# Float32 q and k, two heads' scores in the two halves of the array's rows, in a two-layer hybrid decoder

## The chip, the cores and the metric

The kernel runs on one core of a Trainium2 chip. The metric is the device time of one execution in microseconds; the time before is 262.61 us, the median of three runs (262.25 to 262.67). A core has five engines that run side by side and wait for one another by semaphores: TensorE (PE in the profile, its weight loads PEld), VectorE (DVE), ScalarE (ACT), GpSimd (POOL) and SyncE (SP), which issues most of the transfers.

## The reference

256 positions, width 1024, two layers, everything in float32. The even layer runs a gated MLP (gMLP, which mixes positions by a causal 128 x 128 matrix) and a causal attention of 8 heads (MoBA; with 256 positions there is one key block, so it is plain causal attention); the odd layer runs 16 heads of dilated window attention. Each branch has a SiLU gate, and an output projection adds the result to the residual.

```python
def even_layer(hn, w_in, w_out, ln_g, ln_b, w_s, b_s):
    z = hn @ w_in
    u, v, g_a, q, k, vv, g_b = jnp.split(z, cuts, axis=-1)
    y_a = chunked_gmlp(u, v, ln_g, ln_b, w_s, b_s) * jax.nn.silu(g_a)
    y_b = moba_attention(q.reshape(hs), k.reshape(hs), vv.reshape(hs)).reshape(Bn, S, B_WIDTH)
    y_b = y_b * jax.nn.silu(g_b)
    return jnp.concatenate([y_a, y_b], axis=-1) @ w_out

def odd_layer(hn, w_in, w_out):
    z = hn @ w_in
    q, k, v, g = jnp.split(z, [C_WIDTH, 2 * C_WIDTH, 3 * C_WIDTH], axis=-1)
    y = dilated_mixture(q.reshape(hs), k.reshape(hs), v.reshape(hs)).reshape(Bn, S, C_WIDTH)
    return (y * jax.nn.silu(g)) @ w_out

# in the attentions, per head of 64 columns
logits = q @ k.T * dh ** -0.5        # masked
p = softmax(logits)                  # out = p @ v
# after the layers
return rms_norm(h, final_norm_g)
```

## The kernel before

The projections are products of chunks of 128 inputs. Weights come in halves (four chunks by 512 columns, 1 MB) into three raw slots; ScalarE rounds a quarter of two chunks to float32r (step `round`, L633) and VectorE keeps what is left (step `rest`, L782), so that a product is three float32r matmuls: high x high, low x high, high x low (L1018 to L1022 where the output is turned, with 256 columns, L1059 to L1061 with 512). `ITEMS` are quarters of halves in the order in which TensorE takes them, and each is cut into two half-items. A half-item is 12 matmuls of 256 columns, or 6 of 512 (3 in the output projections).

Everything else is placed between these half-items by tables: `HEADS_AT` gives for a set of heads the half-item at which the steps `scores`, `divide`, `transpose` and `values` stand (one set in the even layer, two in the odd one, eight heads each), `EVEN_AT`, `NORM_AT` and `ODD_AT` place the gMLP, norm and gating steps, `LAST_ROUND` and `LAGS` move rounds and rests. `steps()` makes one list of all this, and every engine walks the same list and does its own part of each step, in that order and never another. So a step that waits on an engine holds up all that stands behind it there.

A head's way: on TensorE `scores` (L1078 to L1080) into one of two score banks, one head a bank; on VectorE the mask and the row's minimum of minus the scaled scores (L927, L931) into one of three slots of `probs`; on ScalarE the exponential (L689); on VectorE `divide` (L937, L939); on TensorE `transpose` (turns by the identity, L970); on ScalarE the copy to `probsT` (L697); and for each four heads on TensorE `values` (L1101), whose matmuls of two heads write the two halves of the output's partitions.

For the scores q and k are split too. A head has 64 rows, so the high part of q and its low part stand above each other in 128 rows (`q_stack`), with the high part of k twice below each other (`k_twice`) and once more the low part over zeros (`k_low`). ScalarE writes the high parts (L645), VectorE the low ones (L828), GpSimd the second copies (`second_copy`, L538). In the even layer VectorE first scales q and k by the norm's factor (step `scale_heads`, L805) into `tanh`. The scores are three float32r matmuls over 128 rows: one of them computes the first tile's high and low parts side by side, and VectorE adds them with the mask (L927).

Of the kernel before, what the change touches and what calls it, by code (L numbers as in the profile page):

```python
# [20 lines left out]
P = 128  # L21
SEQ = 256
TILES = SEQ // P
D = 1024
CHUNKS = D // P
# [3 lines left out]
EVEN_HEADS = 8  # L29
ODD_HEADS = 16  # L30
HEADS_OF_SET = 8
GROUPS = 4
# [13 lines left out]
LAST_ROUND = {2: 6, 3: 7, 4: 13, 5: 10, 6: 6, 7: 9, 8: 9, 9: 12, 10: 11, 11: 17, 12: 19, 13: 19, 14: 20, 15: 16, 16: 20, 17: 22,  # L46
              18: 24, 19: 23, 20: 25, 21: 21, 22: 28, 23: 29}
LAGS = {4: 0, 5: 2, 6: 4, 7: 0, 8: 2, 9: 5, 10: 7, 11: 1, 12: 4, 13: 10, 14: 4, 15: 1}
HEADS_AT = (
# [12 lines left out]
)  # L62
EVEN_AT = (
    (6, ("gelu_inner", 3)), (8, ("gelu_outer", 3)), (11, ("layer_norm", 0)), (17, ("layer_norm", 1)),
    (21, ("mix", 0)), (21, ("mix", 1)), (23, ("gelu_inner", 5)), (25, ("gating", 0)), (24, ("gelu_outer", 5)),
    (26, ("y_pair", 0)), (28, ("mix_u", 0)), (27, ("y_pair", 1)), (33, ("mix_u", 1)), (38, ("gating", 1)),
    (45, ("y_pair", 2)), (46, ("y_pair", 3)),
)
NORM_AT = (
    (-16, ("residual", 0, 0)), (-8, ("residual", 0, 1)), (-5, ("scale", 0)), (-3, ("hidden", 0)),  # L70
    (-2, ("residual", 1, 0)), (-2, ("residual", 1, 1)), (10, ("scale", 1)), (12, ("hidden", 1)),
)
ODD_AT = (
    (4, ("gating", 2)), (5, ("y_pair", 4)), (7, ("y_pair", 5)), (19, ("gating", 3)), (20, ("y_pair", 6)),
    (23, ("y_pair", 7)),
# [68 lines left out]
SPLIT_KINDS = ("query", "key")  # L144
# [3 lines left out]
def steps():  # L148
# [49 lines left out]
    for n, item in enumerate(ITEMS):  # L198
# [27 lines left out]
        if LAST_ITEM_OF_GROUP[g] == n and GROUPS_OF_BANKS[g][0] not in ("gelu", "residual"):  # L226
# [7 lines left out]
            out.append(("evacuate", g))  # L234
# [12 lines left out]
def build(nc, x, x_turned, final_norm_g, ab_w_in, ab_w_out, gmlp_ln_g, gmlp_ln_b, gmlp_w_s, gmlp_b_s,  # L247
# [12 lines left out]
    with ctx:  # L260
# [16 lines left out]
        q_own = sb("q_own", [P, HEADS_OF_SET, SEQ], fp32r)  # L277
        k_parts = sb("k_parts", [P, 3, HEADS_OF_SET, SEQ], fp32r)
# [4 lines left out]
        probs = sb("probs", [P, 3, 3 * P])  # L283
# [19 lines left out]
        yT_lo, k_low, k_own = (k_parts[:, i, :, :] for i in range(3))  # L303
# [9 lines left out]

        q_stack = (yT_hi, yT_hi, q_own)
        k_twice = (yT_lo, yT_lo, k_own)

        k_both = (k_parts[:, 0:2, :, :], k_parts[:, 0:2, :, :], k_parts[:, 1:3, :, :])
# [26 lines left out]
        heads_scaled = sem("heads_scaled")  # L344
# [6 lines left out]
        heads_high, heads_low = sem("heads_high"), sem("heads_low")  # L351
        low_cleared = sem("low_cleared")
        keys_twice = [sem(f"keys_twice{i}") for i in range(2)]
# [10 lines left out]
        low_masked = sem("low_masked")  # L364
# [14 lines left out]
        def wait_emptied(engine, group):  # L379
# [3 lines left out]
            elif GROUPS_OF_BANKS[group][0] in SPLIT_KINDS:  # L383
                engine.wait_ge(heads_low, 2 * count_of_kind(SPLIT_KINDS, group))
# [30 lines left out]
        def split_source(group):  # L415


            return (tanh[:, 0, :], tanh[:, 1, :]) if set_of_heads(group) == 0 else pair(group)

        def set_of_heads(group):  # L420

            return count_of_kind(SPLIT_KINDS, group - 1) // 2

        def heads_of(bank, side):
# [740 lines left out]
```

## Time and profile before

| | |
|---|---|
| median of three runs | 262.61 us |
| profiled execution, span from its first to its last instruction | 258.8 us |
| PE busy | 250.1 us, 97% |
| PEld (weight loads) busy | 223.8 us, 86% |
| DVE busy | 196.3 us, 76% |
| ACT busy | 158.7 us, 61% |
| POOL busy | 25.0 us, 10% |
| memory traffic | 171 GB/s over the span |

The profile is of one execution; its span leaves out what lies ahead of the first instruction and behind the last. Times in the timelines count from the start of the span. The durations of matmuls in it overlap, since a matmul's drain runs beside the next one; what a matmul costs is read from one start to the next. A float32 matmul leaves two records.

### The profile page before, as it was taken

To read this page: it belongs to the slowest core of one execution; us is meant where nothing else is said; L and a number is where in the kernel's file an instruction comes from. 1 tells how busy PE (TensorE), PEld (TensorE's weight loads), DVE (VectorE), ACT (ScalarE), POOL (GpSimd) and SP (SyncE) were. 2 spreads that over 40 slices of the span, in tenths; PEclk is the share of its full clock that TensorE was granted. 3 is DMA by queue.
4 is the path that set the end of the run, shared out by engine and by line. 5 is a ranking of instruction groups with operands and counts; after the bars stand their busy time and mean duration, and the time that the engine had idled before them with its cause. 6 is when DMAs were issued, how large, how long until landed. Compare 5 with 4: busy or idle time off the path is not lost.

```text
span 258.8 us, 4426 instructions
## 1 busy us (share of the span) xinstructions
PE 250.1 (97%) x1646; PEld 223.8 (86%) x1646; DVE 196.3 (76%) x407; ACT 158.7 (61%) x301; POOL 25.0 (10%) x52
## 2 busy tenths in 40 slices
PE   7999999999999999999999999999999999999990
PEld 7889998899878788887888999999989999987870
DVE  2878999998997999739567708398997879863643
ACT  5867794787528952746376637458688676650232
POOL 3007130001010000010200000020003000100021
PEclk9999999999999999999999999999999999999998
DMA  7999879450545566544547960916264440100004
GB/s 232 393 393 331 313 249 331 158 165 0 165 162 163 191 239 221 179 145 163 178 149 260 344 209 3 312 34 212 93 172 157 152 151 26 63 18 0 4 1 162
DMA packets 22453, 44.59 MB, mean 172 GB/s; under 512 B 1056, under 2 KB 1312, under 8 KB 22432
## 3 DMA queue, kind: packets, MB, share of 16 engines
q1 hardware_dynamic: 21712, 43.00, 48.8%
q10 hardware_dynamic: 576, 0.79, 0.9%
q0 software_dynamic: 144, 0.52, 0.6%
q8 instruction: 13, 0.21, 0.3%
q14 instruction: 8, 0.07, 0.1%
HBM read 43.26 MB, written 1.05 MB: 171 GB/s over the span
## 4 chain that ended last, share of the span: by engine, by line
PE 83%; DVE 6%; DMA 4%; ACT 2%; SPq 1%; POOL 1%; issue 1%; POOLq 0%; DVEq 0%; ACTq 0%
PE products L1018 12%; PE products L1020 12%; PE products L1022 12%; PE products L1059 12%; PE products L1061 12%; PE products L1060 12%; DMA w_raw<-in_ab_w_in 4%; PE turned L970 3%; PE attended L1101 3%; DVE w_lo L782 2%; PE scores L1078 1%; PE scores L1080 1%; PE scores L1079 1%; PE scores L1112 1%; DVE probs L931 1%
## 5 line engine op out<-in xcount | busy, mean ns | idle before, releaser
L782 DVE TENSOR_TENSOR w_lo<-w_raw,w_hi 128x1024 fp32r<-128x1024 f32 x74 | 88.9, 1226 | 7.2 <-ACT w_hi L633 6.5
L633 ACT CAST w_hi<-w_raw 128x1024 fp32r<-128x1024 f32 x74 | 75.6, 1046 | 24.8 <-PE products L1022 9.7
L1018 PE MATMUL products<-hnT_hi,w_hi 128*128 128x256 f32 x288 | 82.4, 286 | 0.1
L1022 PE MATMUL products<-hnT_hi,w_lo 128*128 128x256 f32 x288 | 81.5, 283 | 0.0
L1020 PE MATMUL products<-hnT_lo,w_hi 128*128 128x256 f32 x288 | 81.5, 283 | 0.0
L1018 PEld LDWEIGHTS products<-hnT_hi,w_hi 128*128 128x128 f32 x288 | 55.2, 192 | 0.8 <-DVE w_lo L782 0.5
L1020 PEld LDWEIGHTS products<-hnT_lo,w_hi 128*128 128x128 f32 x288 | 55.2, 192 | 0.0
L1022 PEld LDWEIGHTS products<-hnT_hi,w_lo 128*128 128x128 f32 x288 | 55.2, 192 | 0.0
L689 ACT ACTIVATE probs<-probs,least 128x128 f32<-128x128 f32 (+1 forms) x48 | 21.4, 447 | 23.2 <-DVE least L931 23.2
L1059 PE MATMUL products<-w_hi,hnT_hi 128*128 128x512 f32 x80 | 31.9, 398 | 0.1
L1061 PE MATMUL products<-w_lo,hnT_hi 128*128 128x512 f32 x80 | 31.2, 390 | 0.0
L1060 PE MATMUL products<-w_hi,hnT_lo 128*128 128x512 f32 x80 | 31.2, 390 | 0.0
L1059 PE MATMUL products<-w_hi,yT_hi 128*128 128x512 f32 x64 | 25.6, 401 | 0.0
L1060 PE MATMUL products<-w_hi,k_parts 128*128 128x512 f32 x64 | 25.0, 390 | 0.0
L1061 PE MATMUL products<-w_lo,yT_hi 128*128 128x512 f32 x64 | 25.0, 390 | 0.0
L1059 PEld LDWEIGHTS products<-w_hi,hnT_hi 128*128 128x128 f32 x80 | 15.0, 188 | 3.4 <-issue 0.7
L1061 PEld LDWEIGHTS products<-w_lo,hnT_hi 128*128 128x128 f32 x80 | 15.0, 188 | 3.2
L1060 PEld LDWEIGHTS products<-w_hi,hnT_lo 128*128 128x128 f32 x80 | 15.1, 188 | 2.7
L538 POOL CAST k_parts<-k_parts 64x512 fp32r<-64x512 f32 x12 | 8.5, 705 | 76.6 <-ACT k_parts L645 76.1
L1061 PEld LDWEIGHTS products<-w_lo,yT_hi 128*128 128x128 f32 x64 | 12.0, 188 | 2.6
L588 ACT ACTIVATE tanh<-h 128x512 f32<-128x512 f32 x8 | 5.1, 632 | 14.9 <-DVE h L957 14.9
L1059 PEld LDWEIGHTS products<-w_hi,yT_hi 128*128 128x128 f32 x64 | 12.0, 188 | 2.4 <-issue 0.2
(156 smaller groups left out, 337.8 us busy)
## 6 DMA issues: line engine op xcount, KB each, us to landing
w_raw<-in_c_w_in SPq DMA_DIRECT2D x16, 1024.0 KB, 5.4
w_raw<-in_ab_w_in SPq DMA_DIRECT2D x12, 1024.0 KB, 5.4
w_raw<-in_ab_w_out SPq DMA_DIRECT2D x4, 1024.0 KB, 5.0
w_raw<-in_c_w_out SPq DMA_DIRECT2D x4, 1024.0 KB, 5.1
w_raw<-in_ab_w_in SPq DMA_DIRECT2D x4, 256.0 KB, 4.2
w_raw<-in_ab_w_in SPq DMA_DIRECT2D x2, 512.0 KB, 7.5
h<-in_x SPq DMA_DIRECT2D x2, 512.0 KB, 11.3
out<-hn SPq DMA_DIRECT2D x4, 256.0 KB, 2.2
```

The costliest lines, as they stand in the source:

```text
L538: nc.gpsimd.tensor_copy(to[rows_of(1 - side), heads_of(i, side), :], to[rows_of(side), heads_of(i, side), :].bitcast(fp32)).then_inc(keys_ ...
L633: nc.scalar.copy(w_hi[:, n % SPLIT_SLOTS, :, :], w_raw[:, half % RAW_SLOTS, part, :]).then_inc(hi_ready, 1)
L689: last = nc.scalar.activation(probs[:, n % 3, a:b], probs[:, n % 3, a:b], ACT.Exp, scale=-1.0, bias=least[:, n, t:t + 1], accum_out=den[:, ...
L782: nc.vector.tensor_tensor(w_lo[:, n % SPLIT_SLOTS, :, :], w_raw[:, half % RAW_SLOTS, part, :], w_hi[:, n % SPLIT_SLOTS, :, :].bitcast(fp32 ...
L970: return nc.tensor.matmul(to, of, ident[:], is_transpose=True, start=True, stop=True)
L1018: nc.tensor.matmul(to, wh, hi[:, chunk, :], start=begins and c % 2 == 0, stop=False, skip_group_check=True)
L1020: nc.tensor.matmul(to, wh, lo[:, chunk, :], start=False, stop=False, skip_group_check=True)
L1022: last = nc.tensor.matmul(to, wl, hi[:, chunk, :], start=False, stop=ends, skip_group_check=True)
L1059: nc.tensor.matmul(to[:], xh, w_hi[:, slot, half_item, :], start=begins, stop=False)
L1060: nc.tensor.matmul(to[:], xl, w_hi[:, slot, half_item, :], start=False, stop=False)
L1061: last = nc.tensor.matmul(to[:], xh, w_lo[:, slot, half_item, :], start=False, stop=ends)
L1101: last = nc.tensor.matmul(value_bank[rows_of(a), two * SEQ:(two + 1) * SEQ][:, queries], v[:, tile, column:column + HEAD], turned_probs(he ...
```

## The change

q and k are kept in float32 and not split. One tensor `heads` holds two sets of heads (buffers 0 and 1), q and k, in the layout in which the projection leaves them: two heads above each other, 64 rows each. In the even layer VectorE scales straight into it (`scale_heads`), in the odd layer ScalarE copies the banks into it; the splits (L828), the half copies (L645), the second copies on GpSimd (L538), the clearing of `k_low` and the extra mask (L927) are gone.

`scores` on TensorE is done for two heads at once, at the place of the first of them. The even head lies in rows 0 to 63 of the array and writes score bank 0, the odd head in rows 64 to 127 and writes bank 1. Each has one float32 matmul of 256 columns (second tile of queries) and one of 128. As both banks are taken by a pair, a pair waits until both heads of the pair before are masked. `probs` has four slots in place of three. All the placing tables have new numbers.

```diff
-LAST_ROUND = {2: 6, 3: 7, 4: 13, 5: 10, 6: 6, 7: 9, 8: 9, 9: 12, 10: 11, 11: 17, 12: 19, 13: 19, 14: 20, 15: 16, 16: 20, 17: 22,
...
+LAST_ROUND = {2: 3, 3: 9, 4: 12, 5: 6, 7: 11, 8: 12, 9: 14, 11: 28, 12: 18, 14: 23, 15: 16, 16: 20, 17: 22,
...
-        q_own = sb("q_own", [P, HEADS_OF_SET, SEQ], fp32r)
-        k_parts = sb("k_parts", [P, 3, HEADS_OF_SET, SEQ], fp32r)
+        yT_lo = sb("yT_lo", [P, CHUNKS, SEQ], fp32r)
+        heads = sb("heads", [P, 2, 2, PAIRS_OF_SET, SEQ])
...
-        probs = sb("probs", [P, 3, 3 * P])
+        probs = sb("probs", [P, PROBS, 3 * P])
...
+        def heads_at(group, bank):
+
+            of_keys = int(GROUPS_OF_BANKS[group][0] == "key")
+            return heads[:, set_of_heads(group) % 2, of_keys, 2 * bank:2 * bank + 2, :]
...
-                            for side in range(2):
-                                rows = rows_of(side)
-                                last = nc.scalar.copy(to[rows, heads_of(i, side), :],
-                                                      bank[rows, :].rearrange("p (a b) -> p a b", b=SEQ))
-                            last.then_inc(heads_high, 1)
+                    if kind in HEAD_KINDS:
+                        for i, bank in enumerate(pair(n)):
+                            nc.scalar.copy(heads_at(n, i), bank[:].rearrange("p (a b) -> p a b", b=SEQ)
+                                           ).then_inc(heads_copied, 1)
...
-                            tanh[:, i, :].rearrange("p (a b) -> p a b", b=SEQ),
-                            bank[:].rearrange("p (a b) -> p a b", b=SEQ),
+                            heads_at(n, i), bank[:].rearrange("p (a b) -> p a b", b=SEQ),
...
-                    if n >= 3:
-                        dve.wait_ge(probs_turned, n - 2)
+                    if n >= PROBS:
+                        dve.wait_ge(probs_turned, n - PROBS + 1)
                     bank = score_banks[n % 2]
-                    own_low = probs[:, n % 3, 0:P]
-                    nc.vector.tensor_tensor(own_low, bank[:, 3 * P:], mask[:, P:], ALU.add).then_inc(low_masked, 1)
...
-                    nc.tensor.matmul(apart, q[:, i, 0:P], k_both[heads_set][:, :, i, 0:P], start=True, stop=True)
-                    nc.tensor.matmul(bank[:, P:3 * P], q[:, i, P:SEQ], k[:, i, :], start=True, stop=False)
-                    nc.tensor.matmul(bank[:, P:3 * P], q[:, i, P:SEQ], k_low[:, i, :], start=False,
-                                     stop=True).then_inc(scores_done, 1)
+                    if n % 2:
+                        continue
+                    heads_set, i = divmod(n // 2, PAIRS_OF_SET)
...
                     if n >= 2:
+                        pe.wait_ge(masked, n)
+                    for tile, (a, b) in ((1, (P, 3 * P)), (0, (0, P))):
+                        for side in range(2):
+                            rows = rows_of(side)
+                            last = nc.tensor.matmul(score_banks[side][:, a:b],
+                                                    heads[rows, heads_set % 2, 0, i, tile * P:(tile + 1) * P],
+                                                    heads[rows, heads_set % 2, 1, i, 0:(tile + 1) * P],
+                                                    start=True, stop=True)
+                            if tile == 0:
+                                last.then_inc(scores_done, 1)
```

TensorE at the first two heads of the even layer, before; `products` are the projection's banks, `scores` the score banks:

```order
L1061 MATMUL products<-w_lo,hnT_hi 128x512
L1078 MATMUL scores<-k_parts,yT_hi 128x2x128
L1079 MATMUL scores<-k_parts,yT_hi 128x256
L1080 MATMUL scores<-k_parts,yT_hi 128x256
L1078 MATMUL scores<-k_parts,yT_hi 128x2x128
L1079 MATMUL scores<-k_parts,yT_hi 128x256
L1080 MATMUL scores<-k_parts,yT_hi 128x256
L1059 MATMUL products<-w_hi,hnT_hi 128x512
```

And now, one half-item earlier in the same projection (the second one behind the queries'), with the same names and `heads` for q and k:

```order
L998 MATMUL products<-w_lo,hnT_hi 128x512
L1016 MATMUL scores<-heads 128x256 x2
L1016 MATMUL scores<-heads 128x128 x2
L996 MATMUL products<-w_hi,hnT_hi 128x512
L997 MATMUL products<-w_hi,hnT_lo 128x512
L998 MATMUL products<-w_lo,hnT_hi 128x512
```

Six matmuls over 128 rows became four over 64 rows each, two by two on separate halves (`x2`), and the pair moved ahead by a half-item.

VectorE in the first odd set, before: mask and minimum of head 10, a weight split (`w_lo`), mask and minimum of head 11, and the start of the division of head 9 (`ISA` is the mask-and-minimum instruction and the read of its result; `least` is the row's minimum, `den` the denominator):

```order
L927 TENSOR_TENSOR probs<-scores0,mask_odd 128x128
L931 ISA probs,least<-scores0,mask_odd 128x256
L931 ISA least 128x1
L931 ISA probs,least<-scores0,probs 128x128
L931 ISA least 128x1
L782 TENSOR_TENSOR w_lo<-w_raw,w_hi 128x1024
L927 TENSOR_TENSOR probs<-scores1,mask_odd 128x128
L931 ISA probs,least<-scores1,mask_odd 128x256
L931 ISA least 128x1
L931 ISA probs,least<-scores1,probs 128x128
L931 ISA least 128x1
L937 RECIPROCAL den<-den 128x2
```

And now at the same two heads, behind the division of head 9 and with a split and the division of head 10 at the end:

```order
L868 ISA probs,least<-scores0,mask_odd 128x256
L868 ISA least 128x1
L868 ISA probs,least<-scores0,mask_odd 128x128
L868 ISA least 128x1
L868 ISA probs,least<-scores1,mask_odd 128x256
L868 ISA least 128x1
L868 ISA probs,least<-scores1,mask_odd 128x128
L868 ISA least 128x1
L752 TENSOR_TENSOR w_lo<-w_raw,w_hi 128x1024
L874 RECIPROCAL den<-den 128x2
L876 TENSOR_SCALAR probs<-probs,den 128x128
L876 TENSOR_SCALAR probs<-probs,den 128x256
```

The two heads of a pair stand one behind the other, each without the extra mask, and the division of the first comes behind both and behind a split.

## Rows read from the trace of the kernel before

**Rows 1.** Page, parts 1 and 2: busy us (share) and 40 slices.

```profile
PE 250.1 (97%) x1646; PEld 223.8 (86%) x1646; DVE 196.3 (76%) x407; ACT 158.7 (61%) x301; POOL 25.0 (10%) x52
...
PEclk9999999999999999999999999999999999999998
```

**Rows 2.** Page, part 4: chain's shares; the waits of PE: releaser, total, times, longest.

```profile
PE 83%; DVE 6%; DMA 4%; ACT 2%; SPq 1%; POOL 1%; issue 1%; POOLq 0%; DVEq 0%; ACTq 0%
...
PE scores L1112 <- DVE least L931: 0.3, 1, 0.3
```

**Rows 3.** Timeline of PE at two heads' scores: start, duration, line, out<-in, shape, count.

```profile
45.60 0.39 PE L1061 MATMUL products<-w_lo,hnT_hi 128*128 128x512 f32 x1
45.82 0.28 PE L1078 MATMUL scores<-k_parts,yT_hi 128*128 128x256 f32 x1
...
46.54 0.40 PE L1059 MATMUL products<-w_hi,hnT_hi 128*128 128x512 f32 x1
46.77 0.40 PE L1060 MATMUL products<-w_hi,hnT_lo 128*128 128x512 f32 x1
```

**Rows 4.** Timeline of PE, gMLP mixing in float32 on the whole array.

```profile
77.43 2.02 PE L1112 MATMUL scores<-hn 128*128 128x128 f32 x16 [0.29 <-DVE least L931]
79.21 0.48 PE L1059 MATMUL products<-w_hi,hnT_hi 128*128 128x512 f32 x1
79.53 0.39 PE L1060 MATMUL products<-w_hi,hnT_lo 128*128 128x512 f32 x1
```

**Rows 5.** Timeline of PE at a values step; then its line in that window, by forms.

```profile
83.53 0.40 PE L1061 MATMUL products<-w_lo,hnT_hi 128*128 128x512 f32 x1
83.86 0.87 PE L1101 MATMUL attended<-probsT,v 128*64 128x256 f32 x8
84.56 0.82 PE L1101 MATMUL attended<-v 128*64 128x256 f32 x8
85.31 0.50 PE L1059 MATMUL products<-w_hi,hnT_hi 128*128 128x512 f32 x1
85.65 0.39 PE L1060 MATMUL products<-w_hi,hnT_lo 128*128 128x512 f32 x1
...
L1101 PE MATMUL attended<-probsT,v x8: 272/326/430, 83.9 to 84.5; 128*64 128x256 f32 x4, 128*64 128x128 f32 x4
```

**Rows 6.** Groups by line: out<-in, shapes, count; busy us, mean ns; idle before.

```profile
L828 DVE TENSOR_TENSOR k_parts<-products,k_parts 64x512 fp32r<-64x512 f32 x8 | 5.5, 689 | 5.3 <-ACT k_parts L645 5.2
...
L645 ACT CAST k_parts<-products 64x512 fp32r<-64x512 f32 x8 | 4.6, 581 | 2.0 <-PE products L1022 1.8
...
L927 DVE TENSOR_TENSOR probs<-scores,mask_odd 128x128 f32<-128x128 f32 x16 | 4.6, 286 | 0.3 <-PE scores L1080 0.2
...
L828 DVE TENSOR_TENSOR k_parts<-tanh,k_parts 64x512 fp32r<-64x512 f32 x4 | 4.1, 1024 | 0.1
```

**Rows 7.** Timeline of PE ahead of the mixing; idle time and releaser in brackets.

```profile
76.08 0.39 PE L1061 MATMUL products<-w_lo,hnT_hi 128*128 128x512 f32 x1
...
76.59 0.32 PEld L970 LDWEIGHTS turned<-ident,probs 128*128 128x128 f32 x3 [0.55 <-DVE probs L939]
```

**Rows 8.** Timelines of DVE and of ACT at the first heads of the odd layer.

```profile
172.85 0.29 DVE L927 TENSOR_TENSOR probs<-scores,mask_odd 128x128 f32<-128x128 f32 x1
173.06 0.41 DVE L931 CUSTOM_DVE_ANT_0 probs<-scores,mask_odd 128x256 f32<-128x256 f32 x1
...
173.61 1.22 DVE L782 TENSOR_TENSOR w_lo<-w_raw,w_hi 128x1024 fp32r<-128x1024 f32 x1
174.75 0.17 DVE L937 RECIPROCAL den<-den 128x2 f32<-128x2 f32 x1
...
175.41 0.28 DVE L927 TENSOR_TENSOR probs<-scores,mask_odd 128x128 f32<-128x128 f32 x1
...
173.72 0.40 ACT L689 ACTIVATE probs<-probs,least 128x128 f32<-128x128 f32 x1 [3.02 <-DVE least L931]
...
174.62 1.03 ACT L633 CAST w_hi<-w_raw 128x1024 fp32r<-128x1024 f32 x1
```

More of the change, by code:

```diff
@@ L31 @@
 HEADS_OF_SET = 8
+PAIRS_OF_SET = HEADS_OF_SET // 2
+PROBS = 4
 GROUPS = 4
@@ L233, in steps @@
                     out.append(("rest", rounded.pop(0)))
-            out.append(("evacuate", g))
+            else:
+                out.append(("evacuate", g))
             if GROUPS_OF_BANKS[g][0] == "value":
@@ L301, in build @@
         meanvar = sb("meanvar", [P, TILES, nc.vector.BN_AGGR_DIM])
-        yT_lo, k_low, k_own = (k_parts[:, i, :, :] for i in range(3))
         ones = v[:, 0, 0:P]
@@ L382, in wait_emptied @@
                 engine.wait_ge(act_emptied, count_of_kind(VALUE_KINDS, group))
-            elif GROUPS_OF_BANKS[group][0] in SPLIT_KINDS:
-                engine.wait_ge(heads_low, 2 * count_of_kind(SPLIT_KINDS, group))
+            elif GROUPS_OF_BANKS[group][0] in HEAD_KINDS:
+                if group < FIRST_ODD:
+                    engine.wait_ge(heads_scaled, 2 * count_of_kind(HEAD_KINDS, group))
+                else:
+                    engine.wait_ge(heads_copied, 2 * count_of_kind(HEAD_KINDS, group) - 4)
             elif GROUPS_OF_BANKS[group][0] == "residual":
@@ L413, in rows_of @@
             return slice(side * HEAD, (side + 1) * HEAD)
-        def split_source(group):
-            return (tanh[:, 0, :], tanh[:, 1, :]) if set_of_heads(group) == 0 else pair(group)
         def set_of_heads(group):
-            return count_of_kind(SPLIT_KINDS, group - 1) // 2
-        def heads_of(bank, side):
-            return slice(4 * bank + side, 4 * bank + side + 3, 2)
+            return count_of_kind(HEAD_KINDS, group - 1) // 2
+        def heads_at(group, bank):
+            of_keys = int(GROUPS_OF_BANKS[group][0] == "key")
+            return heads[:, set_of_heads(group) % 2, of_keys, 2 * bank:2 * bank + 2, :]
         def turned_y(n):
@@ L552, in _ @@
                                     base=P, pattern=[[-1, 2 * P]], channel_multiplier=1).then_inc(mask_built, 1)
-            for i in range(2):
-                pool.wait_ge(mask_built, 2)
-                second_copy(0, i)
             for t in range(TILES):
@@ L565, in _ @@
             root_of_squares(3)
-            for group in (1, 2):
-                for i in range(2):
-                    second_copy(group, i)
             pool.wait_ge(gated, 3)
@@ L637, in _ @@
                     act.wait_ge(products_done, LAST_ITEM_OF_GROUP[n] + 1)
-                    if kind in SPLIT_KINDS:
-                        to = (q_stack if kind == "query" else k_twice)[set_of_heads(n)]
-                        for i, bank in enumerate(split_source(n)):
-                            if set_of_heads(n) == 0:
-                                act.wait_ge(heads_scaled, 2 * count_of_kind(SPLIT_KINDS, n - 1) + i + 1)
-                            for side in range(2):
-                                rows = rows_of(side)
-                                last = nc.scalar.copy(to[rows, heads_of(i, side), :],
-                                                      bank[rows, :].rearrange("p (a b) -> p a b", b=SEQ))
-                            last.then_inc(heads_high, 1)
+                    if kind in HEAD_KINDS:
+                        for i, bank in enumerate(pair(n)):
+                            nc.scalar.copy(heads_at(n, i), bank[:].rearrange("p (a b) -> p a b", b=SEQ)
+                                           ).then_inc(heads_copied, 1)
                     elif kind == "value":
@@ L688, in _ @@
                     for t, (a, b) in enumerate(((0, P), (P, 3 * P))):
-                        last = nc.scalar.activation(probs[:, n % 3, a:b], probs[:, n % 3, a:b], ACT.Exp,
+                        last = nc.scalar.activation(probs[:, n % PROBS, a:b], probs[:, n % PROBS, a:b], ACT.Exp,
                                                     scale=-1.0, bias=least[:, n, t:t + 1],
@@ L1086, in _ @@
                     for i in range(3):
-                        last = turn(turn_bank[:, i * P:(i + 1) * P], probs[:, n % 3, i * P:(i + 1) * P])
+                        last = turn(turn_bank[:, i * P:(i + 1) * P], probs[:, n % PROBS, i * P:(i + 1) * P])
                     last.then_inc(probs_turned, 1)
```

85 lines of the change are left out of this document (20 added, 65 removed), and 24 rows, old and new, of the table HEADS_AT.

## The prediction

> **What bounds the kernel now.** I read the page's busy shares first, then the chain, then TensorE's own waits, and last the stretches around the steps that change. TensorE is busy 250.1 of 258.8 us, with the granted clock at 9 tenths or more in every slice but the last, and VectorE 196.3 [rows 1]. The chain that ended last is 83% TensorE [rows 2]. TensorE's own waits are short: the one that the view lists in the attention stages is 0.3 us before the gMLP mixing [rows 2]. So TensorE issues almost without a gap, and the other engines lie beside it. Two things can move the end: what the changed steps take on TensorE itself, and the few gaps in its row of matmuls.
>
> **Scores on TensorE, before.** Two heads are six float32r matmuls of 256 columns, from 45.82 to 46.54 us: 0.72 us. The product in front starts 0.22 us earlier, which is a product's own pace (0.23), so going in costs nothing, and coming out neither [rows 3]. With 24 heads that is 12 x 0.72 = 8.6 us.
>
> **Scores on TensorE, after.** Two heads become four float32 matmuls: for each half of the rows one of 256 columns and one of 128. No row of before has a matmul on half of the rows, so I bound it by two neighbours. First, float32 on the whole array: the gMLP mixing, 8 matmuls of 128 columns, leaves 16 records in 77.43 to 79.21 us [rows 4], so a matmul is two records and a record of 128 columns costs 1.78 / 16 = 0.111 us (0.222 for 256). A pair one after the other would be 4 x 0.222 + 4 x 0.111 = 1.33 us. Second, float32 on two halves of the array's columns: the values step (L1101) has exactly the same set, per two heads 8 records, four of 256 and four of 128 columns, and they run from 83.86 to 84.56 us, 0.70 us where one after the other they would take 1.33 [rows 5]. The two halves run at once. I take this row for the two halves of the rows, since it is the only one with a split array: 1.33 / 2 = 0.67 us steady.
>
> The same rows show what a visit to the split array costs at its edges. The product ahead starts at 83.53 and would be over by 83.76 at 0.23 each; the second product behind starts at 85.65, so the first should have started at 85.42. The visit takes 85.42 - 83.76 = 1.66 us for two halves of 0.67: 0.33 us is lost going in and out [rows 5]. The mixing, float32 on the whole array, takes 79.53 - 0.23 - 77.43 = 1.87 us by the same reckoning, at most 0.09 above its 1.78 [rows 4], so I put the loss down to the split and not to the type. A pair then costs 0.67 + 0.33 = 1.00 us, against 0.72: +0.28 us, 12 times, +3.4 us. Two pairs (heads 14/15 and 18/19) now stand directly behind a values step, and if each of the three changes of shape there costs half of 0.33, they save 0.16 each: -0.3. **Sum of this term: +3.0 us, all on the path**, since nothing else runs on TensorE meanwhile.
>
> No run here shows the edges for halves of the rows. The Trainium skill's page "TensorEngine Tiling (Array Packing)", section Key Properties, says that changing the tiling mode drains TensorE while changing the tile alone does not; by it the loss stands here as at L1101, and the sum is the same. The rule on the other side is under the second rival.
>
> **What goes away on the other engines.** VectorE loses 24 splits of L828 (20 at 0.69 and four at 1.02: 17.9 us) and 24 extra masks of L927 (24 x 0.286 = 6.9). ScalarE loses 24 copies of half the height in L645 (24 x 0.58 = 13.9 us) and gets eight of full height, of the same 512 elements a partition: 8 x 0.58 = 4.6 us [rows 6]. GpSimd loses its second copies. All of this I cost at **nothing on the path**: it is covered by the row of products, and with TensorE never waiting long there is nothing for the freed 25 us of VectorE to shorten. It shows in VectorE's busy time (about 171) and in fewer gaps.
>
> **The gaps.** The largest in the attention stages lie together: at 76.08 a product is followed by a turn at 76.59 instead of 76.31 (0.28), with a division of VectorE as its releaser, and its three turns at 0.11 each would end at about 76.92 while the mixing starts at 77.43 (0.5) [rows 4, 7]. That is 0.78 us, all waits for VectorE. The new order puts the mixing two to three half-items later and relieves VectorE, so at most 0.78 is won, nothing if VectorE is as late again, and I take 0.6, near the end with the dropped work.
>
> **The new wait.** A pair uses both score banks, so the next pair waits until VectorE has masked both heads, and behind it in TensorE's queue stand all products. From the rows the pace of VectorE in this stage is: mask and minimum of a head 172.85 to 173.61, less the dropped L927 (until 173.06, 0.21) = 0.55 us, a split 1.14 (173.61 to 174.75), a division 0.66 (174.75 to 175.41); of ScalarE an exponential 0.90 (173.72 to 174.62) and a split about 1.0; from one engine to the next 0.11 (173.61 to 173.72) [rows 8]. The tightest place is in the first odd set. From the start U of the pair 8/9: masks of head 8 from U+1.15 to 1.7, split to 2.85, division 8 to 3.5, head 9 to 4.05, split to 5.2, division 9 to 5.9. TensorE does three half-items of 12 x 0.12 us and the turn of head 8 (0.35) and reaches pair 10/11 at U+5.7; head 9 was masked at 4.05: no wait. The pair ends at 6.7, VectorE masks 10 and 11 until 7.95, splits until 9.1 and divides head 10 (exponential done at 8.4) until 9.75; TensorE, after a half-item, a turn and a half-item, wants the turn of head 10 at 9.95. It fits with 0.2 us to spare. The other pairs stand two half-items (2.7 us) or more apart, against 1.1 us for masking two heads. I price the wait at 0, and at 0.5 us for each of the two or three tight places if VectorE runs late: 0 to +1.5.
>
> **Moved ahead of all this:** splits stand in clumps of up to five, and the mask of the odd layer is built behind four splits instead of two. A product needs its own split only, and VectorE has 25 us less to do. Cost 0; if a clump delays one split by another's length (1.14), 1.1 us once. The transfers are issued by SP as splits free the raw slots; DMA is 4% of the chain [rows 2], so a transfer that comes a split later stays hidden behind the products.
>
> **Sum.** +3.0 - 0.6 = +2.4 us. The profiled execution spans 258.8 us and would span 261.2; the runs' median is 262.61, 3.8 us above the span for what lies around it, which does not change: **265.0 us**.
>
> **Rivals.**
> 1. *The halves of the rows run one after the other.* For it: no row shows such halves at once, and there both streams write all 128 partitions, which those of L1101 do not. Against it: L1101 runs two float32 streams at once without loss. A pair is then 1.33 + 0.33 = 1.66 us, +0.94, 12 times +11.3; less 0.3 and 0.6: 273.0 us.
> 2. *The halves run at once, and the change of shape costs nothing.* For it: both shapes keep all 128 columns of the array, unlike L1101, and the losses at L1101's edges may belong to its columns. Against it: the same rows, the only ones with a split. A pair is 0.67, -0.05 each, -0.6; with the 0.78 of gaps gone -1.4: 261.2 us, faster. This decides the sign: break-even is an edge cost of about 0.05 + 0.78 / 12 = 0.12 us per pair, where L1101 shows 0.33. The page "TensorE: Matmul & The Clock Gate" of the Trainium skill, section Measured speedup vs the span model, gives a pack of tiles the length of one matmul and about 4 ns for each further tile, with no price for entering; by that rule the time is this rival's.
> 3. *As forecast, but the banks bind.* Pairs that wait for both masks stall TensorE 0.5 us at most of the eleven later pairs: +3 to +5 more, 268 to 270 us. For it: two heads now need both banks, where before one head was masked while the next was computed. Against it: the walk above, with the tightest place fitting.
>
> **How the numbers follow.** Forecast 0.55 (263.6 to 266.6: 0.2 us less or more for the edges of all pairs and the gaps not won, and up to 1.5 of new waits), rival 2 0.23 (260.7 to 262.3), rival 1 0.13, rival 3 0.09. The range 260.8 to 268.5 takes in the forecast, nearly all of rival 2 and the lower end of rival 3, and leaves out rival 1. A measurement here can tell about 0.2%, 0.5 us, from no change. Faster by more (under 262.1): rival 2 nearly whole, 0.21. Within: the forecast's lower tail and the rest of rival 2, 0.11. Slower: 0.68.
>
> **What would show it.** In the profile after: a pair's four matmuls start within about 0.67 us, with two records starting at nearly the same time (rival 1: in 1.3 us); the product in front lies 0.1 us further off than its pace, and the first product behind takes 0.34 us to the next (rival 2: neither). VectorE's busy time is near 171 us and the span still follows TensorE. TensorE's waits list no score line over 0.5 us in total (rival 3: several). The forecast is wrong if splitting the rows costs nothing at its edges, or if the two halves do not overlap.

## The result and the profile after

The changed kernel takes 263.65 us (median of 6 runs, 263.39 to 264.84) against 261.49 us before in the same comparison: ratio 1.0108, 95% interval 1.0081 to 1.0134. The six runs before lie in two groups, 260.53 to 260.72 and 262.25 to 262.67. By the ratio the change is slower by some 2.8 us, and the profiled execution spans 261.6 us, before 258.8.

Page of the changed kernel, part 1, and the shares of its chain; beside [rows 1] and [rows 2]:

```profile
PE 252.8 (97%) x1670; PEld 224.2 (86%) x1670; DVE 175.1 (67%) x359; ACT 149.7 (57%) x285; POOL 15.9 (6%) x39
...
PE 80%; DMA 8%; DVE 7%; ACT 2%; issue 1%; POOLq 0%; POOL 0%; DVEq 0%; ACTq 0%
```

VectorE is 21.2 us shorter, ScalarE 9.0, GpSimd 9.1, and the span is 2.8 us longer. TensorE has the same share of the span. In the chain the largest rise is that of DMA, 8% instead of 4%; TensorE has 80% of it instead of 83%.

A pair of heads in the odd layer, timeline of TensorE (start, duration, line, out<-in, shape, count), and behind it the view of line L1016 over this one pair (minimum, median and maximum of a duration in ns, first and last start in us):

```profile
171.54 0.28 PE L959 MATMUL products<-hnT_hi,w_lo 128*128 128x256 f32 x1
171.75 0.92 PE L1016 MATMUL scores<-heads 64*128 64x256 f32 x8
172.60 0.39 PE L955 MATMUL products<-hnT_hi,w_hi 128*128 128x256 f32 x1
172.82 0.28 PE L957 MATMUL products<-hnT_lo,w_hi 128*128 128x256 f32 x1
```

```profile
L1016 PE MATMUL scores<-heads x8: 269/324/480, 171.7 to 172.4; 64*128 64x256 f32 x4, 64*128 64x128 f32 x4
```

Eight records of 256 and 128 columns start within 0.7 us, where one after the other they would take 1.33: the halves of the rows do run at once. The edges are there as well. The product ahead starts 0.21 before the pair instead of 0.12, and the first product behind takes 0.22 to the next instead of 0.12. From product to second product the visit takes 172.82 - 171.54 - 0.24 = **1.04 us**, and the other pairs that wait for nothing are alike to 0.02. Two pairs stand directly behind a values step and spare its way out, about 0.2 us each.

The mixing, where [rows 7] and [rows 4] showed the gaps of before; timeline of TensorE:

```profile
81.53 0.49 PE L907 MATMUL turned<-ident,probs 128*128 128x128 f32 x3
81.86 1.06 PE L1052 MATMUL scores<-hn 128*128 128x128 f32 x8
```

Three turns of 0.11 and then the mixing at once: that gap is gone. But there is a new one ahead of the first pair. Its timelines of TensorE, VectorE and ScalarE (idle time ahead and its releaser in brackets):

```profile
44.41 0.39 PE L998 MATMUL products<-w_lo,hnT_hi 128*128 128x512 f32 x1
45.52 0.92 PE L1016 MATMUL scores<-heads 64*128 64x256 f32 x8 [0.72 <-DVE heads L769]
```

```profile
43.64 1.22 DVE L752 TENSOR_TENSOR w_lo<-w_raw,w_hi 128x1024 fp32r<-128x1024 f32 x1 [1.70 <-ACT w_hi L609]
44.78 1.28 DVE L769 TENSOR_TENSOR heads<-products,rstd_rows 128x512 f32<-128x512 f32 x2
```

```profile
42.56 2.00 ACT L609 CAST w_hi<-w_raw 128x1024 fp32r<-128x1024 f32 x2 [2.05 <-DMA w_raw<-in_ab_w_in]
```

Read it from the end. The pair starts 1.11 us after the last product; the second pair, which waits for nothing, stands 0.32 behind its product, so 0.79 is lost. It waits for the scaling of the queries' banks (L769). That stands in VectorE's queue behind the last of a clump of splits (L752), the split waits for ScalarE's rounding (L609), and the rounding for a transfer. No other score line waits, and no turn in the odd layer.

**Where the 2.8 us are.** From the first product to the last, starts as the traces have them: 251.91 - 5.55 = 246.36 us before, 254.81 - 5.76 = 249.05 after, +2.7. The pairs give 12 x (1.04 - 0.72) - 2 x 0.2 = +3.4, the new gap +0.8, the gaps that went -1.4 (0.73 at the mixing, 0.43 in four small ones of the even and odd layers, 0.28 at 16.3 us, which is back in some of the runs below): +2.8. The list leaves out 0.25 us more between the first two products, so it closes to about 0.3 us. The first product starts 0.2 us later, and the tail is the same.

### The profile page after: what moved, and what is told of

It reads as the page before. It is cut to its first block, busy times and chain, and to the rows that moved or that the text cites. A ratio compares the mean times of both kernels' runs of the same rounds, so it can differ in the third digit from the quotient of the medians.

```text
span 261.6 us, 4381 instructions
## 1 busy us (share of the span) xinstructions
PE 252.8 (97%) x1670; PEld 224.2 (86%) x1670; DVE 175.1 (67%) x359; ACT 149.7 (57%) x285; POOL 15.9 (6%) x39
## 4 chain that ended last, share of the span: by engine, by line
PE 80%; DMA 8%; DVE 7%; ACT 2%; issue 1%; POOLq 0%; POOL 0%; DVEq 0%; ACTq 0%
PE products L996 12%; PE products L998 12%; PE products L997 12%; PE products L955 11%; PE products L957 10%; PE products L959 10%; DMA w_raw<-in_ab_w_in 7%; PE scores L1016 4%; DVE w_lo L752 4%; PE turned L907 3%; PE attended L1041 3%; DMA hn<-in_x_turned 1%; DVE w_lo L757 1%; ACT w_hi L609 1%; PE scores L1052 1%
## 5 line engine op out<-in xcount | busy, mean ns | idle before, releaser
L752 DVE TENSOR_TENSOR w_lo<-w_raw,w_hi 128x1024 fp32r<-128x1024 f32 x74 | 88.7, 1228 | 22.4 <-ACT w_hi L609 21.8
L609 ACT CAST w_hi<-w_raw 128x1024 fp32r<-128x1024 f32 x74 | 75.8, 1048 | 39.2 <-PE products L959 13.6
L955 PE MATMUL products<-hnT_hi,w_hi 128*128 128x256 f32 x288 | 83.6, 290 | 0.0
L997 PE MATMUL products<-w_hi,yT_lo 128*128 128x512 f32 x64 | 25.0, 390 | 0.0
L868 DVE CUSTOM_DVE_ANT_0 probs<-scores,mask_odd 128x256 f32<-128x256 f32 (+1 forms) x32 | 10.0, 354 | 10.9 <-PE scores L1016 10.6
```

Source lines behind the costliest of these rows:

```text
L609: nc.scalar.copy(w_hi[:, n % SPLIT_SLOTS, :, :], w_raw[:, half % RAW_SLOTS, part, :]).then_inc(hi_ready, 1)
L752: nc.vector.tensor_tensor(w_lo[:, n % SPLIT_SLOTS, :, :], w_raw[:, half % RAW_SLOTS, part, :], w_hi[:, n % SPLIT_SLOTS, :, :].bitcast(fp32 ...
L868: last = nc.vector.tensor_tensor_reduce(out=probs[:, n % PROBS, a:b], in0=bank[:, a:b], in1=mask[:] if t else mask[:, P:], scale=-SCALE, s ...
L955: nc.tensor.matmul(to, wh, hi[:, chunk, :], start=begins and c % 2 == 0, stop=False, skip_group_check=True)
L997: nc.tensor.matmul(to[:], xl, w_hi[:, slot, half_item, :], start=False, stop=False)
```

## Experiments

My theory: the cost is the entering and leaving of the split array (about 0.39 us at each of 12 visits, with the halves at once), plus the wait that the new order of the first weights makes, less gaps. Against it stand that float32 work itself is dear, that the halves don't overlap, and that the new places or banks are what costs. Differences to the changed kernel are those of the ratios to the kernel before, times 260.8 us; as each ratio is known to 0.6 us or more either way, a difference of a few tenths says nothing by itself, and the timelines have to show it.

| run | median us | ratio to before, 95% | against the changed kernel |
|---|---|---|---|
| two visits a pair | 268.95 | 1.0309 (1.0283 to 1.0335) | +5.2 |
| each matmul twice | 271.75 | 1.0417 (1.0387 to 1.0447) | +8.1 |
| all 128 rows | 267.96 | 1.0291 (1.0242 to 1.0339) | +4.8 |
| float32r in halves | 258.85 | 0.9927 (0.9901 to 0.9953) | -4.7 |
| early order of before | 262.94 | 1.0095 (1.0060 to 1.0130) | -0.3 |
| work added on VectorE | 267.04 | 1.0224 (1.0189 to 1.0259) | +3.0 |
| all places of before | 265.37 | 1.0177 (1.0149 to 1.0206) | +1.8 |
| before, mixing later | 262.33 | 1.0065 (1.0037 to 1.0092) | (+1.7 to before) |
| pairs beside values steps | 273.29 | 1.0461 (1.0430 to 1.0493) | +9.2 |
| the same in float32r | 268.63 | 1.0291 (1.0260 to 1.0323) | +4.8 |
| float32r, not split | 259.97 | 0.9961 (0.9940 to 0.9981) | -3.8 |
| float32r, early order of before | 257.09 | 0.9866 (0.9841 to 0.9891) | -6.3 |

### Is it the edge of a visit?

**Two visits a pair.** The 256-column matmuls stay, the 128-column ones come three products later.

```
-for tile, (a, b) in ((1, (P, 3 * P)), (0, (0, P))):   # at the step "scores"
+score_tile(heads_set, i, 1)                           # at the step "scores"
+    if postponed and c == 0:                          # in the next product
+        score_tile(*postponed.pop(), 0)
```

> The changed kernel with each pair's scores cut in two visits: the two 256-column matmuls stand where the pair stood, the two 128-column matmuls behind the first three matmuls of the next product. The same matmuls on the same data, only 12 more entries into and exits from the split array. Theory (a visit loses about 0.37 us at its edges, read as 1.04 us from the product's pace in to the product's pace out, less 0.65 to 0.67 for the records): +12 x 0.37 = +4.4 us against the changed kernel, 3.6 to 4.8 with two pairs whose one edge lies at a values step. Rival (the cost of a pair is the float32 work, wherever it stands): within 0.5 us of the changed kernel. Rival (waits on masks and banks): 0 to +1, since the 128-column scores come a third of a microsecond later.

```profile
173.92 0.28 PE L972 MATMUL products<-hnT_hi,w_lo 128*128 128x256 f32 x1
174.13 0.70 PE L926 MATMUL scores<-heads 64*128 64x256 f32 x4
...
174.98 0.28 PE L970 MATMUL products<-hnT_lo,w_hi 128*128 128x256 f32 x1
175.10 0.29 PE L972 MATMUL products<-hnT_hi,w_lo 128*128 128x256 f32 x1
175.32 0.49 PE L926 MATMUL scores<-heads 64*128 64x128 f32 x4
...
175.96 0.28 PE L970 MATMUL products<-hnT_lo,w_hi 128*128 128x256 f32 x1
```

Measured +5.2 us. In TensorE's timeline the two visits take 174.98 - 173.92 - 0.24 = 0.82 and 175.96 - 175.10 - 0.24 = 0.62, together 1.44 against 1.04: one more visit costs 0.40 us with no matmul added, 12 times 4.8. The gap before the first pair is larger too, 1.47 in the profiled execution instead of 0.79. The two rivals allowed +1 at most.

**Each matmul twice.**

```
-for tile, (a, b) in ((1, (P, 3 * P)), (0, (0, P))):
+for tile, (a, b), again in ((1, (P, 3 * P), 0), (0, (0, P), 0), (1, (P, 3 * P), 1), (0, (0, P), 1)):
```

> The changed kernel with each pair's four matmuls issued twice in the same visit (same result, the scores are announced by the second set). Theory (the halves run at once and edges are paid per visit): a second set costs only its steady 0.65 us, so +12 x 0.65 = +7.8 us. Rival (the halves run one after the other): +12 x 1.33 = +16 us. Rival (a pair's whole 1.04 us belongs to its matmuls, not to entering and leaving): +12 x 1.04 = +12.5 us.

```profile
174.82 0.28 PE L959 MATMUL products<-hnT_hi,w_lo 128*128 128x256 f32 x1
175.03 1.58 PE L1016 MATMUL scores<-heads 64*128 64x256 f32 x16
...
176.77 0.28 PE L957 MATMUL products<-hnT_lo,w_hi 128*128 128x256 f32 x1
```

Measured +8.1. The visit takes 1.95 - 0.24 = 1.71 us, 0.66 to 0.67 more than with one set. That is the steady price of a pair, half of what its records take singly. So 1.04 is 0.66 of work and 0.38 of edges, and the halves overlap wholly.

**All 128 rows.** `rows = rows_of(side)` becomes `rows = slice(0, P)` at the scores.

> The changed kernel with the same four float32 matmuls per pair, but each over all 128 rows, so the array is not split and no two run at once (each head's scores then hold the sum of two heads: the output is that of other scores, the time is that of the same instructions). Theory (split costs edges, float32 does not): a pair is 4 x 0.222 + 4 x 0.111 = 1.33 us without edges against 1.04 with, +0.29 x 12 = +3.5, and +0.4 for the two pairs that lose a saved edge behind a values step: +3.9 us. Rival (the edge belongs to the change between float32r and float32): 1.33 + 0.37 = 1.70 a pair, +0.66 x 12 = +7.9 us. Rival (the halves were never at once): about 0.

```profile
173.28 0.28 PE L959 MATMUL products<-hnT_hi,w_lo 128*128 128x256 f32 x1
173.40 1.47 PE L1016 MATMUL scores<-heads 128*128 128x256 f32 x8
...
174.83 0.28 PE L957 MATMUL products<-hnT_lo,w_hi 128*128 128x256 f32 x1
```

Measured +4.8 with a wide interval. A pair takes 1.55 - 0.24 = 1.31 us, what its records take one after the other, with 0.12 ahead of it as between products. Float32 alone has no edge to pay. Per pair it costs 0.27 more than the halves: 10 x 0.27, 2 x 0.46 for the pairs behind values steps and 0.5 more at the first pair make +4.1; the profiled execution is 4.2 us longer.

The weight loads (PEld) show where the edge arises. First the loads of the changed kernel's pair at 171.75 and of the first product behind it, then those of the pair over all 128 rows:

```profile
171.75 0.73 PEld L1016 LDWEIGHTS scores<-heads 64*128 64x128 f32 x8
172.60 0.19 PEld L955 LDWEIGHTS products<-hnT_hi,w_hi 128*128 128x128 f32 x1
```

```profile
173.28 1.40 PEld L1016 LDWEIGHTS scores<-heads 128*128 128x128 f32 x8
```

Over all rows the first load starts 0.12 us ahead of its matmul (173.40), beside the product ahead, as loads do between products. On the halves the first load starts only with its own matmul (171.75), and on the way out the product's load does so too (172.60), each time 0.2 us after the last matmul of the other shape started. This is so at all 34 changes of shape in the trace of the changed kernel. So no weight load runs beside the matmul ahead when the shape changes.

**Float32r in halves.** `heads` gets the type fp32r, nothing else.

> The changed kernel with q and k kept as float32r, not split (less exact scores): the same four matmuls of a pair on halves of the rows, in one pass each. A 256-column float32r matmul takes 0.12 us here; if the halves run at once a pair's records take 0.12 + 0.06 to 0.12 = 0.18 to 0.24 us. Theory (the edge belongs to the split of the array): 0.55 to 0.61 a pair against 1.04: -5.2 to -5.9 us. Rival (the edge belongs to float32): 0.18 to 0.24 a pair, -9.6 to -10.3 us. Rival (halves of float32r don't run at once): 0.36 to 0.48 + 0.37, -2.3 to -3.7 us.

```profile
170.75 0.28 PE L959 MATMUL products<-hnT_hi,w_lo 128*128 128x256 f32 x1
170.96 0.44 PE L1016 MATMUL scores<-heads 64*128 64x256 f32 x4
...
171.56 0.28 PE L957 MATMUL products<-hnT_lo,w_hi 128*128 128x256 f32 x1
```

A pair takes 0.81 - 0.24 = 0.57 us, so with one pass instead of two the 0.21 and 0.22 at the edges are unchanged: they belong to the split, not to the type. Twelve times -0.47 is -5.7; measured -4.7, as the gap before the first pair (1.25) and one new wait of a turn (0.6) took 1.1 back. The four runs agree on one reading. The Trainium skill's page "TensorEngine Tiling (Array Packing)", section Key Properties, says that a change of the tiling mode drains TensorE. The 0.38 to 0.40 us lost at each visit agree with that; the drain itself stands in no record here. By the Trainium skill's page "TensorE: Matmul & The Clock Gate", section Measured speedup vs the span model, a pack of tiles lasts as long as one matmul and about 4 ns for each further tile. The steady part agrees with that, as the two halves start 7 ns apart and a second set adds 0.66 us; the time of rival 2, by which a pair is 0.67 us, does not come out, as the visit takes 1.04.

### What did the new order do?

**Early order of before.** LAST_ROUND and LAGS up to item 11 from the kernel before, the rest as changed.

> The changed kernel with the rounds and rests of weights up to item 11 in the order of the kernel before (no clump of four rests ahead of item 10), the rest as changed. Theory (the 0.88 us at 44.68 to 45.52 before the first pair comes from that clump: VectorE stands on rests whose transfers are late, and the scaling of the queries' banks is queued behind them): that gap goes, -0.9 us against the changed kernel, up to -1.5 where the gap was larger. Rival (the transfers would be as late in any order): 0. Rival (the gap only moves to the next product that needs a rest): -0.9 + 0.9 = 0, with a wait of a product for w_lo in its place.

```profile
44.70 0.39 PE L998 MATMUL products<-w_lo,hnT_hi 128*128 128x512 f32 x1
45.01 0.92 PE L1016 MATMUL scores<-heads 64*128 64x256 f32 x8
```

The gap is gone: 0.31 from product to pair. The time moved by -0.3, which the interval can't tell from nothing. The profiled execution is 0.4 us shorter: two of TensorE's very first products stand 0.43 us apart where 0.23 is their pace, which took 0.4 of the 0.8 us back long before the pair. Whether the other runs lost the same is not on record. That the order is the cause of the gap is shown by counting: all six executions with the changed early order lose 0.8 to 2.1 us before the first pair (0.79, 1.47, 1.40, 1.29, 1.25, 2.05), none of the six with the old one does.

**Float32r, early order of before.** The two edits above together.

> The changed kernel with q and k in float32r, not split (less exact scores), its own places, and the early order of weights of the kernel before. In the float32r kernel with the changed early order the product before the first pair stood 1.57 us ahead of the pair, where 0.32 is its pace. Theory (that gap is the clump's): it goes, -0.7 to -1.25 us against the float32r kernel, 257.6 to 258.2, about 0.989 of the kernel before. Rival (the wait only moves to the next turn, where 0.6 us is lost already): 0 to -0.3.

```profile
PE 95%; DMA 1%; ACT 1%; DVE 0%; POOLq 0%; issue 0%; POOL 0%; ACTq 0%
```

257.09 us: -1.6 against float32r alone (0.9866 to 0.9927), more than the gap of 1.25 there, since the turn that followed it late (0.6) waits no more either. The chain of its page is 95% TensorE, and behind the first product no two of its matmuls start more than 0.35 us apart, but for one 0.49 between the layers. It is the fastest version here, 3.5 us under the kernel before, at the price of q and k that are rounded and not split.

**Work added on VectorE.** Behind each head's masks:

```
+for i in range(2):
+    nc.vector.tensor_tensor(spare[:, n % 3, i, :], mask[:], mask[:], ALU.add)
```

> The changed kernel with two idle additions of 256 columns on VectorE behind each head's masks (24 heads, about 0.7 us each: some 17 of the 25 us that the change took from VectorE come back; the result is untouched). Theory A (what VectorE was relieved of is worth nothing by itself, but the new order spends it): the walk through the first odd set had 0.2 us to spare at the turn of head 10, where three such additions now stand ahead: a wait of 1.5 to 2 us there, and one of the same kind in the two other sets at most: +1.5 to +5 us. Theory B (relief worth nothing, order or not): under +0.5 us. Rival (VectorE is what bounds the attention stages): +10 us or more.

```profile
183.58 0.28 PE L962 MATMUL products<-hnT_hi,w_lo 128*128 128x256 f32 x1
185.25 0.55 PE L910 MATMUL turned<-ident,probs 128*128 128x128 f32 x3 [1.39 <-DVE probs L879]
```

VectorE's busy time rose by 15.2 us, the kernel by 3.0 and its profiled execution by 3.7. 1.26 of that is a larger gap at the first pair, ahead of any added work. The others are two turns, 1.0 us at 52.5 and 1.5 here (the turn starts 1.67 behind the product, whose pace is 0.12), and this one is the turn of head 10, the place with 0.2 us to spare in the walk ahead of the result. So most of VectorE's freed time is worth nothing, as some 13 of the 15.2 us that came back cost no time, and yet the new order needs some of it.

**All places of before**, with the new scores: every table from LAST_ROUND to ODD_AT from the kernel before.

> The changed kernel with all of its attention, layer and weight steps at the places of the kernel before (scores of two heads, float32 and four slots stay). Theory (placing matters only through single waits; the edges stay): the gap before the first pair goes (-0.9 to -1.5), up to 0.8 of gaps around the mixing comes back, the two saved edges are lost (+0.4), and two pairs stand where the second head of the pair ahead is masked at that very place, about 0.6 us each: -0.5 to +2 against the changed kernel. Rival (the new places are what the pairs need at all): +3 us or more, with waits of the scores for VectorE at most pairs.

```profile
59.74 0.92 PE L1015 MATMUL scores<-heads 64*128 64x256 f32 x8 [1.93 <-DVE least L867]
```

Measured +1.8, at the upper end of the theory. The gap before the first pair is gone (-0.8), and here the third pair waits 2.0 us for the masks of the pair ahead: rival 3 of the prediction, at one place. So the new places kept the banks from binding. The early wait was no price of that: with the new places and the early order of before (the run of that name) no score line waits.

**Before, mixing later.** In the kernel before, `(21, ("mix", 0)), (21, ("mix", 1))` becomes `(24, ("mix", 0)), (23, ("mix", 1))`.

> The kernel before with one edit: the gMLP mixing of tile 1 two and of tile 0 three half-items later, where the changed kernel has it. Theory (0.5 of the 0.78 us near 76 us is the mixing that waits for VectorE's masks): -0.3 to -0.8 us against the kernel before. Rival (VectorE at 76% is as late two items on): 0.

```profile
82.02 0.52 PE L970 MATMUL turned<-ident,probs 128*128 128x128 f32 x3 [1.75 <-ACT v L697]
```

```profile
78.57 2.92 ACT L633 CAST w_hi<-w_raw 128x1024 fp32r<-128x1024 f32 x3
81.40 0.47 ACT L697 COPY v<-turned 128x384 f32<-128x384 f32 x1
```

Against the theory: +1.7, not -0.3 to -0.8. The wait of the mixing is gone, but the mixing had stood ahead of the next turn, and that turn now comes 1.9 us too early: ScalarE copies the turned probabilities of the head before only after three roundings. The 0.5 us ahead of the mixing [rows 4, 7] could not be had by this one move.

### Can the edge be shared or avoided?

**Pairs beside values steps**, with the early order of before, in float32 and in float32r. HEADS_AT gets new places for heads 4 to 7 of each set, and

```
+SCORES_AHEAD = {0: (4, 5), 2: (12, 13), 3: (16, 17), 4: (20, 21)}   # these directly ahead of values step n
```

> The changed kernel with the early order of weights as in the kernel before and with eight of the twelve pairs placed directly ahead of or directly behind a values step (two were so in the changed kernel). The same matmuls. Theory (an edge is paid where the shape of the array changes to whole and back, and 0.2 us of it is saved where a visit to the split array borders on another): 6 x 0.2 = -1.2 us against the kernel with the early order alone, about -1.6 against the changed kernel, and 0 to +1 if a pair behind a values step has to wait for the masks of the pair ahead of it. Rival (edges are paid per step, whatever borders on it): 0 against the early order alone.

> As the kernel with eight pairs next to values steps and the early order, but q and k in float32r, not split (less exact scores). Theory (the three savings add up): -4.8 for the type, -0.3 to -0.9 for the early order, -1.2 for the edges: -6.3 to -6.9 us against the changed kernel, about 0.985 of the kernel before. Rival (the shorter pairs leave VectorE less time, waits eat it up): -4.8 or less.

```profile
62.35 0.28 PE L964 MATMUL products<-hnT_hi,w_lo 128*128 128x256 f32 x1
62.56 0.92 PE L1021 MATMUL scores<-heads 64*128 64x256 f32 x8
...
64.87 0.92 PE L1021 MATMUL scores<-heads 64*128 64x256 f32 x8
...
65.94 0.28 PE L962 MATMUL products<-hnT_lo,w_hi 128*128 128x256 f32 x1
...
72.45 0.40 PE L1003 MATMUL products<-w_lo,hnT_hi 128*128 128x512 f32 x1
77.72 0.90 PE L912 MATMUL turned<-ident,probs 128*128 128x128 f32 x3 [4.87 <-DVE probs L881]
...
78.85 0.63 PE L1002 MATMUL products<-w_hi,hnT_lo 128*128 128x512 f32 x1
79.27 0.63 PE L1003 MATMUL products<-w_lo,hnT_hi 128*128 128x512 f32 x1
```

```profile
73.52 3.49 DVE L757 TENSOR_TENSOR w_lo<-w_raw,w_hi 128x1024 fp32r<-128x1024 f32 x3
...
77.11 0.55 DVE L881 TENSOR_SCALAR probs<-probs,den 128x128 f32<-128x128 f32 x2
```

The saving is real: pair, values step and pair take 65.94 - 62.35 - 0.24 = 3.35 us, where apart they are 1.04 + 1.66 + 1.04 = 3.74, so 0.2 for each border. The kernel lost 9.2 us all the same (4.8 in float32r, where -6.3 to -6.9 was expected). I had put a division behind three splits (73.52), and the turn that needs it waited 5 us; six smaller waits elsewhere make another 4.0. That one wait also cost the clock. The view by windows (window, its length, busy time and count of PE, PEld, DVE, ACT and POOL, granted clock, DMA's share, GB/s):

```profile
74.00:76.00 2.00, 0.00 (x0) 0.00 (x0) 2.00 (x3) 0.00 (x0) 0.00 (x0) 0.98 0.22 16
76.00:77.70 1.70, 0.00 (x0) 0.00 (x0) 1.66 (x5) 0.00 (x0) 0.00 (x0) 0.50 0.66 242
...
79.30:82.20 2.90, 2.90 (x8) 2.29 (x7) 2.32 (x8) 0.00 (x0) 0.40 (x1) 0.50 0.94 351
```

While TensorE stood idle the granted clock fell from 2.4 GHz (0.98 as the mean of the first row) to 1.2 GHz (0.50), and the products behind it ran 0.43 us apart instead of 0.23, nine of them, until 82.7: some 2.3 us more with the turn and the product next to it.

**Float32r, not split.** With the early order of before; each head's keys lie in their half of the rows, with zeros in the other, and the scores go over all 128 rows (three slots of probabilities).

```
-heads[rows, heads_set % 2, 1, i, 0:(tile + 1) * P]
+heads[:, heads_set % 2, 1 + side, i, 0:(tile + 1) * P]   # zeros in the other head's rows
```

> The early order, with q and k in float32r, not split, and the array not split either: each head's keys lie in one half of the rows with zeros in the other, so a head's scores are matmuls over all 128 rows (less exact scores; three slots of probabilities, as the zeros take the room of the fourth; keys are copied in halves: some 4 us more on ScalarE and 2 on VectorE). Theory (no split, no edge): a pair is 4 x 0.12 = 0.48 us at most, against 0.565 read in the float32r kernel on halves and 1.04 in the changed one: -6.7 for the pairs, -0.3 to -0.9 for the early order: -7 to -7.6 us against the changed kernel. Rival (the edge belongs to leaving and entering the run of products, not to the split): 4 x 0.12 + 0.37 = 0.85 a pair: -2.3 to -3.2 us.

```profile
170.82 0.28 PE L969 MATMUL products<-hnT_hi,w_lo 128*128 128x256 f32 x1
170.94 0.58 PE L1028 MATMUL scores<-heads 128*128 128x256 f32 x4
...
171.53 0.28 PE L967 MATMUL products<-hnT_lo,w_hi 128*128 128x256 f32 x1
```

```profile
PE scores L1028 <- DVE least L878: 1.0, 1, 1.0
PE turned L917 <- ACT hn L675: 0.9, 1, 0.9
PE turned L917 <- DVE probs L886: 0.8, 1, 0.8
```

A pair takes 0.71 - 0.24 = 0.47 us as expected, without an edge. Yet the time is 3.8 us under the changed kernel, not 7: three new waits, 3.3 us by the starts, took the rest. Whether they come from the third slot, the longer copies or the shorter pairs was not tried apart.

## Why the prediction was right, and where it was not

The side and the size held: +2.4 us was forecast, from 258.8 to 261.2, and the span became 261.6. The step from the span to the time was mis-sized. The prediction adds 3.8 us for what lies around the span, the median of 262.61 less 258.8. In every execution with both on record the time is 1.7 to 1.9 us above the span (here 263.45 and 261.6), so the span of 258.8 belongs to an execution of some 260.6 us and not to one near the median. With 1.8 for that term the sum gives 263.0, not 265.0; 263.65 was measured.

1. *The scores.* The mechanism was right: halves at once, and an edge that belongs to the split. The term was +3.0 and measured +3.4. The steady part is 0.66 as taken from [rows 5] (0.67); the edge is 0.38 to 0.40, not 0.33. The halves of the rows cost a little more to enter than those of the columns: behind the first weight load the next one starts 0.11 us later here, and 0.05 later at the values step.
2. *Freed time of VectorE and ScalarE at nothing.* Right for the sum. VectorE's 175 instead of 171 us is a mistake of reckoning: the prediction sums durations, but in [rows 8] a mask lasts 0.29 and the next instruction starts 0.21 after it, 0.08 of overlap. In the trace all 24 masks overlap the instruction behind them so and 19 the one ahead, 3.6 us in all, while the 24 splits of L828 overlap next to nothing: 24.7 - 3.6 = 21.1 us of busy time is what went.
3. *The gaps.* -0.6 was taken; the place named gave 0.73, others another 0.4, and 0.28 at 16.3 us varies from run to run.
4. *The new wait at 0.* Right in the profile after for the banks and for the odd layer; the one score line that waits (0.72) waits for the scaling of item 5. The walk's tightest place is where added work made TensorE wait in the odd layer.
5. *"A transfer that comes a split later stays hidden."* **This step failed.** It was priced at 0, and at 1.1 us once if a clump delayed a split. The clump did not delay a split that a product needs. It delayed the scaling of the queries, which is queued behind the clump and which the first pair waits for: 0.8 us in the profile, up to 2.1 in other runs. The chain's 4% of DMA in [rows 2] became 8%. I had walked the odd layer with care and the first weights not at all.

Terms 1, 3 and 5 miss by +0.4, -0.8 and +0.8, which leaves +0.4; that the sum came within 0.4 us of the span is partly luck. Rival 1 is excluded by the doubled matmuls, rival 2 by the two visits and by the whole rows. Rival 3 does not show in the changed kernel; waits of its kind stand at one place each in other orders (2.0 us with all places of before, 0.5 and 1.0 with pairs beside values steps, 1.2 with float32r not split). The four slots of probabilities were not tried apart.

## What to carry to other kernels

A matmul that runs on half of the array together with another saves half of its time only while TensorE stays in that shape. Price each visit by the product ahead and the second product behind it, look whether the next weight load starts ahead of its matmul, and gather work in one visit before splitting more of it. In a kernel that TensorE bounds, as here, most of the time freed elsewhere is worth nothing until an order spends it; when steps move, walk every in-order queue from the transfer to the step that waits, the first weights too. A gap that is closed at one place may have been the cover of a later wait, so compare starts over the whole span.

## What was not expected of the hardware

An edge of a visit costs the same 0.2 us on each side for float32 in two passes and float32r in one, and also between a split of the columns and one of the rows on the way in (0.20 us ahead of a pair, behind a values step as behind a turn); what a border saves is the way out. The weight load starts with its matmul at each of these changes, and ahead of it within a shape. And a pause of 5.3 us on TensorE cost some 7: half the clock for the 4.4 us of products behind it.
